# Splitting the first slabs, moving softplus to GpSimd and re-staging the attention of a decoder trunk on eight cores

## What was changed

The first two slabs are loaded in two pieces, 256 columns first and the other 768 after the second input block; VectorE splits the two small pieces, and the first products take the passes in another order. The last three products with all ones (the window sums) are divided: two before the second tile's last passes, one after. All of softplus but its first steps and its reciprocal goes to GpSimd. `k_squares_hi(3)` on ScalarE goes ahead of the square root of the recurrence's third part. In the attention there are four buffers of turned weights, the turned halves rotate over banks 4, 5 and 7, VectorE copies the second half for five of the nine units, the sigmoids of units 5, 7 and 8 are divided into halves, the mixed values are in two parts around the turning of unit 7, and the last logits move ahead of the turning of units 4 and 5.

```diff
+PIECE = 2 * P
...
+        first = PIECE if n < FIRST_SLABS else 0
+        sp.dma_start(self.raw[:, n % RING, first:D], self.slabs[n][:, first:D]).then_inc(self.loaded[n % RING], 16)
+    def load_piece(self, sp, n):
+        sp.dma_start(self.raw[:, n, 0:PIECE], self.slabs[n][:, 0:PIECE]).then_inc(self.piece_in[n], 16)
+    def split_piece(self, dve, n):
+        dve.wait_ge(self.piece_in[n], 16)
+        dve.tensor_copy(self.hi[:, n, 0:PIECE], self.raw[:, n, 0:PIECE]).then_inc(self.piece_hi, 1)
+        dve.wait_ge(self.piece_hi, n + 1)
+        dve.tensor_tensor(self.lo[:, n, 0:PIECE], self.raw[:, n, 0:PIECE], self.hi[:, n, 0:PIECE].bitcast(F32),
+                          ALU.subtract).then_inc(self.piece_lo, 1)
...
-TURNS = [("T", 0), ("T", 1), ("L", 4), ("O", 0), ("T", 2), ("T", 3), ("L", 6), ("O", 1), ("T", 4), ("T", 5), ("L", 7),
-         ("O", 2), ("T", 6), ("O", 3), ("T", 7), ("T", 8), ("small", 0), ("O", 4)]
+TURNED_BY_DVE = (0, 1, 4, 5, 8)
+MIXED_FIRST = 4
+TURNS = [("T", 0), ("T", 1), ("L", 4), ("O", 0), ("T", 2), ("T", 3), ("L", 6), ("O", 1), ("L", 7), ("T", 4), ("T", 5),
+         ("T", 6), ("O", 2), ("mixed", 0), ("T", 7), ("mixed", 1), ("T", 8), ("O", 4), ("small", 0)]
...
-                banks.give(("T", UNIT_ORDER[i], part), (4, 5, 7)[part])
+                banks.give(("T", UNIT_ORDER[i], part), (4, 5, 7)[turned % 3])
+                turned += 1
...
-            banks.give((kind, i), 3 if kind == "small" else 6 + i % 2)
+            banks.give((kind, i), 3 if kind == "small" else 6)
...
-            (wt,) = tensors(s, ("weights_by_key", [P, 2, TOK * P], F32))
+            (wt,) = tensors(s, ("weights_by_key", [P, SLOTS, TOK * P], F32))
...
+                    order = [(j, s) for j in range(2) for s in range(3)] if last else [(0, 0), (0, 1), (1, 0), (1, 1), (0, 2),
+                                                                                       (1, 2)]
...
+                        if last and (j, s) == (1, 0):
+                            window_sums(0, 2)
...
+                window_sums(2, 3)
...
             lru_decay(2)
+            k_squares_hi(3)
             lru_root(2)
             head_scales("ks", 2)
-            k_squares_hi(3)
...
             sigmoids(4)
-            sigmoids(5)
+            sigmoids(5, (0,))
             turned(2)
+            sigmoids(5, (1,))
             turned(3)
             sigmoids(6)
+            sigmoids(7, (0,))
             turned(4)
             turned(5)
-            sigmoids(7)
+            sigmoids(7, (1,))
+            sigmoids(8, (0,))
             turned(6)
-            sigmoids(8)
+            sigmoids(8, (1,))
             turned(7)
             turned(8)
...
+            def softplus():
+                pool.wait_ge(reciprocal_ready, 1)
+                o.did(pool.tensor_tensor(s, ex, s2, ALU.mult))
...
+                for c in (13, 11, 9, 7, 5, 3, 1):
+                    o.after()
+                    o.did(pool.tensor_tensor(p, p, s2, ALU.mult))
+                    o.after()
+                    o.did(pool.tensor_scalar(p, p, 1.0 / c, None, ALU.add))
...
             pool.tensor_copy(by_head_r[:, :], by_head[:, :]).then_inc(by_head_ready, 1)
+            softplus()
             w.split_lo_pool(pool, 6)
...
+            def turned(step):
+                key = ("T", UNIT_ORDER[step], 1)
+                banks.wait_filled(dve, key)
+                if step >= SLOTS:
+                    banks.wait_filled(dve, ("O", GROUP_OF[step - SLOTS]))
+                banks.take(dve.tensor_copy(wt[:, step % SLOTS, 512:1024], banks.out(key)), key)
...
             for step in range(SLOTS):
                 weights(step)
+            turned(0)
+            turned(1)
             weights(4)
             weights(5)
             output(0)
             weights(6)
             output(1)
+            turned(4)
+            turned(5)
             weights(7)
             output(2)
             weights(8)
             output(3)
+            turned(8)
+            output(4)
             small_output()
-            output(4)
```

More of the change, by code:

```diff
@@ L146, in __init__ @@
             sem(n) for n in ("slab_hi_ready", "slab_lo_ready_dve", "slab_lo_ready_pool", "slab_of_tile_used"))
+        self.piece_in = [sem(f"first_piece{n}_in") for n in range(FIRST_SLABS)]
+        self.piece_hi, self.piece_lo = sem("first_piece_hi"), sem("first_piece_lo")
         self.last_use = slab_uses()
@@ L193, in split_hi @@
                 self.wait_used(act, n - RING)
-            act.activation(self.hi[:, r, :], self.raw[:, r, :], ACT.Copy).then_inc(self.hi_ready, 1)
+            first = PIECE if n < FIRST_SLABS else 0
+            act.activation(self.hi[:, r, first:D], self.raw[:, r, first:D], ACT.Copy).then_inc(self.hi_ready, 1)
             self.next["act"] = n + 1
@@ L200, in _split_lo @@
             eng.wait_ge(self.hi_ready, n + 1)
-            part = slice(0, D) if n < FIRST_SLABS else cols
+            part = slice(PIECE, D) if n < FIRST_SLABS else cols
             eng.tensor_tensor(self.lo[:, r, part], self.raw[:, r, part], self.hi[:, r, part].bitcast(F32), ALU.subtract
@@ L299, in bank_plan @@
                 ring += 1
+    turned = 0
     for kind, i in TURNS:
@@ L473, in _ @@
                 if k == 0:
+                    w.load_piece(sp, 0)
+                    w.load_piece(sp, 1)
+                elif k == 1:
                     w.load(sp, 0)
@@ L543, in first_x @@
                     pe.wait_ge(xw_hi, k + 1)
[L544 to L558, removed]
@@ L560, in window_sums @@
-            def window_sums():
+                    last = k == KT - 1
+                    order = [(j, s) for j in range(2) for s in range(3)] if last else [(0, 0), (0, 1), (1, 0), (1, 1), (0, 2),
+                                                                                       (1, 2)]
+                    for j, s in order:
+                        wt_, part = passes(j, k)[s]
+                        if k == 0 and s == 0:
+                            pe.wait_ge(w.piece_hi, j + 1)
+                        elif k == 0 and s == 1:
+                            pe.wait_ge(w.piece_lo, j + 1)
+                        elif k == 2 and s == 0:
+                            pe.wait_ge(w.hi_ready, j + 1)
+                        elif k == 2 and s == 1:
+                            w.ready(pe, j)
+                        elif j == 0 and s == 2:
+                            pe.wait_ge(xw_lo, k + 1)
+                        if last and (j, s) == (1, 0):
+                            window_sums(0, 2)
+                        for c, (a, b) in enumerate(CUT):
+                            mm = pe.matmul(banks.out(("x", j, c))[:, 0:b - a], wt_, xw[:, k, part, a:b],
+                                           start=k == 0 and s == 0, stop=last and s == 2)
+                            if last and s == 2:
+                                banks.fill(mm, ("x", j, c))
@@ L561, in window_sums @@
+                window_sums(2, 3)
+            def window_sums(first, end):
                 pe.wait_ge(const_in, 16 * 4)
                 pe.wait_ge(sq_added, KT - 1)
-                for c, (a, b) in enumerate(CUT):
+                for c, (a, b) in list(enumerate(CUT))[first:end]:
                     banks.wait_free(pe, ("sum", c))
@@ L713, in values @@
                 for step in steps:
-                    for part in range(3 if UNIT_ORDER[step] == HEADS else 2):
+                    for part in range(2):
                         banks.wait_read(pe, ("T", UNIT_ORDER[step], part))
@@ L719, in values, with mixed_values @@
                         banks.wait_read(pe, ("v", t, 0))
[L720 to L733, removed]
+                for t in range(KT):
+                    for step in steps:
+                        u = UNIT_ORDER[step]
+                        b = (u % 2) * HD
+                        mm = pe.matmul(banks.out(key)[b:b + HD, 0:P], v_tok[:, t, u * HD:(u + 1) * HD],
+                                       wt[:, step % SLOTS, t * P:(t + 1) * P], start=t == 0, stop=t == KT - 1,
+                                       skip_group_check=True)
+                banks.fill(mm, key)
+            def mixed_values(half):
+                (step,), key = VALUE_GROUPS[3], ("O", 3)
+                if half == 0:
+                    for part in range(3):
+                        banks.wait_read(pe, ("T", HEADS, part))
+                    banks.wait_free(pe, key)
+                    pe.wait_ge(v_pages_in, 16)
+                for t in range(MIXED_FIRST) if half == 0 else range(MIXED_FIRST, TOK):
                     for part, source in enumerate((v_pages, v_tok)):
@@ L738, in values @@
                             mm = pe.matmul(banks.out(key)[c * BLOCK:(c + 1) * BLOCK, part * P:(part + 1) * P],
-                                           wt[:, at_, first:first + BLOCK], cached[:, c * P:(c + 1) * P],
+                                           wt[:, step % SLOTS, first:first + BLOCK], cached[:, c * P:(c + 1) * P],
```

(66 more changed lines are left out.)

22 lines of the change are left out of this document (13 added, 9 removed).

## The program it belongs to

```python
def sb_attend(q, k, v, bias, q_pos, k_pos):
    z = (jnp.einsum('bqhd,bkhd->bhqk', q, k).astype(jnp.float32) * (HD_A ** -0.5)
         + bias.astype(jnp.float32)[None, :, None, None])
    causal = k_pos[None, :] < q_pos[:, None]
    log_keep = jnp.where(causal, jax.nn.log_sigmoid(-z), 0.0)
    log_after = lax.cumsum(log_keep, axis=3, reverse=True) - log_keep
    w = jnp.where(causal, jnp.exp(jax.nn.log_sigmoid(z) + log_after), 0.0)
    return jnp.einsum('bhqk,bkhd->bqhd', w.astype(v.dtype), v)

def even_mixer(xn, h0, conv_buf, attend, w_in, gq, gk, sb_bias, w_conv, b_conv, w_r, b_r, w_i, b_i, lam, w_out):
    proj = xn @ w_in                       # xn is the RMS-normalised input
    q, k, v, xb, gb = jnp.split(proj, [W_A, 2 * W_A, 3 * W_A, 3 * W_A + W_B], axis=-1)
    ...                                    # q and k are RMS-normalised per head
    o_a = attend(q, k, v, sb_bias).reshape(b, t, W_A)
    xc, new_buf = causal_dwconv(xb, conv_buf, w_conv, b_conv)
    h, h_last = rglru(xc, h0, w_r, b_r, w_i, b_i, lam)   # log_a = -8 * r * softplus(-lam)
    o_b = h * jax.nn.gelu(gb)
    out = jnp.concatenate([o_a, o_b], axis=-1) @ w_out
```

## Baseline

| quantity | value |
|---|---|
| time, median of 3 runs (lowest to highest) | 571.13 us (570.37 to 571.21) |
| profiled execution: its own time, span of the slowest core | 570.7 us, 568.8 us |
| spans of the eight cores | 565.8 to 568.8 us |
| PE (TensorE matmul) busy | 546.7 us, 96% |
| DVE (VectorE), ACT (ScalarE), POOL (GpSimd) busy | 237.9, 224.2, 80.4 us |
| chain that ended last, by engine | PE 80%, ACT 6%, DVE 4%, issue 3%, DMA 2%, POOL 1% |
| PE waiting for DVE at L575 (first bank of the third x tile) | 0.7 us |
| PE waiting for ACT at L725 (values of a pair of heads) | 0.8 us |
| granted TensorE clock in the 40 slices, in tenths | 8 or 9 throughout |

### One profiled run, no edit

How to read it: one execution, slowest core, us unless ns; L and a number is a source line. 1 busy time by engine, 2 the same in 40 slices (tenths; PEclk the granted TensorE clock), 3 DMA queues, 4 the chain that set the end, 5 groups by cost and what they waited for, 6 DMA issues and landing times.

```text
span 568.8 us, 10597 instructions; the slowest of 8 cores (565.8 to 568.8 us)
## 1 busy us (share of the span) xinstructions
PE 546.7 (96%) x4349; PEld 516.1 (91%) x4349; DVE 237.9 (42%) x543; ACT 224.2 (39%) x386; POOL 80.4 (14%) x152
## 2 busy tenths in 40 slices
PE   2999999999999988999999999999999999999998
PEld 2988998988686747999999999999999999999998
DVE  2989573865446475133333320011722333333000
ACT  4953628689698465242212210132424222221000
POOL 0040222232121000111111110000011111111000
PEclk9999999999899999999999999999999999999999
DMA  8933012140566499998998888887779998888850
GB/s 218 323 122 112 2 37 75 38 158 29 222 244 235 141 274 326 290 333 274 265 292 271 285 279 281 288 281 260 233 224 268 300 318 303 284 279 277 281 172 16
DMA packets 37968, 126.72 MB, mean 223 GB/s; under 512 B 4640, under 2 KB 7968, under 8 KB 37408
## 3 DMA queue, kind: packets, MB, share of 16 engines
q1 hardware_dynamic: 37632, 121.85, 65.9%
q0 software_dynamic: 288, 4.19, 1.9%
HBM read 119.00 MB, written 7.02 MB: 222 GB/s over the span
## 4 chain that ended last, share of the span: by engine, by line
PE 80%; ACT 6%; DVE 4%; issue 3%; SPq 3%; DMA 2%; POOL 1%; ACTq 0%; DVEq 0%; POOLq 0%
PE psum L761 58%; PE psum L575 7%; PE psum L614 7%; DMA slab_raw<-slabs 2%; PE psum L659 1%; SPq L472 1%; PE psum L725 1%; PE psum L708 1%; ACT lru_i L890 1%; SPq L481 1%; ACT weights_by_key L1043 1%; PE psum L738 1%; PE psum L696 1%; DVE xc_then_h L1299 1%; PE psum L629 1%
## 5 line engine op out<-in xcount | busy, mean ns | idle before, releaser
L761 PE MATMUL psum<-xn_a,slab_whole 128*128 128x138 f32 (+1 forms) x1536 | 181.8, 281 | 0.0
L761 PEld LDWEIGHTS psum<-xn_a,slab_whole 128*128 128x128 f32 x1536 | 181.4, 190 | 0.0
L761 PE MATMUL psum<-hidden,slab_whole 128*128 128x138 f32 x768 | 90.6, 281 | 0.0
L761 PEld LDWEIGHTS psum<-hidden,slab_whole 128*128 128x128 f32 x768 | 90.4, 190 | 0.0
L575 PE MATMUL psum<-xn_window_split,slab_hi 128*128 128x344 f32 (+1 forms) x288 | 69.6, 321 | 0.7 <-DVE xb_padded L1279 0.7
L1091 ACT ACTIVATE gate_conv<-gate_padded,params 128x142 f32<-128x142 f32 x48 | 24.3, 505 | 95.6 <-DVE gate_padded L1538 95.6
L1525 DVE TENSOR_TENSOR x_residual<-x_residual,psum 128x138 f32<-128x138 f32 (+1 forms) x32 | 9.6, 299 | 106.4 <-PE psum L761 106.4
L1535 DVE TENSOR_TENSOR gate_padded<-psum,rms_scale_own 128x132 f32<-128x132 f32 (+1 forms) x48 | 14.2, 295 | 92.3 <-PE psum L761 87.1
L575 PEld LDWEIGHTS psum<-xn_window_split,slab_hi 128*128 128x128 f32 x288 | 50.3, 189 | 2.0 <-issue 1.1
L575 PE MATMUL psum<-xn_window_split,slab_lo 128*128 128x344 f32 (+1 forms) x144 | 46.3, 322 | 0.0
L614 PE MATMUL psum<-slab_hi,xn_window_split 128*128 128x512 f32 x128 | 42.8, 409 | 0.0
(11 more groups left out here) (201 smaller groups left out, 683.3 us busy)
## 6 DMA issues: line engine op xcount, KB each, us to landing
slab_whole<-slabs SPq DMA_DIRECT2D x176, 512.0 KB, 4.9
slab_raw<-slabs SPq DMA_DIRECT2D x20, 512.0 KB, 5.0
x_window<-x SPq DMA_DIRECT2D x8, 517.0 KB, 12.0
k_pages_of_sequence<-slab_raw SPq DMA_DIRECT2D x1, 2048.0 KB, 7.0
v_pages_of_sequence<-slab_raw SPq DMA_DIRECT2D x1, 2048.0 KB, 7.6
k_pages<-k_pages_of_sequence SPq DMA_DIRECT2D x1, 2048.0 KB, 9.7
v_pages<-v_pages_of_sequence SPq DMA_DIRECT2D x1, 2048.0 KB, 13.6
out_cv<-v_tokens_odd SPq DMA_DIRECT2D x2, 512.0 KB, 7.1
```

The costliest lines, as they stand in the source:

```text
L761: mm = pe.matmul(out[:, first:T], w.whole_block(n + r, k), src[:, r * KT + k, first:T], start=start and r == 0 and i == 0, stop=stop and last)
```

## Forecast, written ahead of the run

TensorE, busy 96% of the span and carrying 80% of the chain that ended last, was taken as the bound; 2.5 + 2.5 + 2.6 = 7.6 us off 571.1 us gave 563.5 us, range 560.0 to 567.0.

## Timing with the edit

Faster: a run takes 0.99% less time than it did.

| | before | after |
|---|---|---|
| time, median | 571.17 us | 564.96 us (564.76 to 566.26, 4 runs) |
| ratio | | 0.9901, 95% interval 0.9875 to 0.9928 |
| span of the slowest core in the profiled execution | 568.8 us | 563.2 us |
| spans of the eight cores | 565.8 to 568.8 us | 559.6 to 563.2 us |

The time lies inside the range of the prediction, 1.5 us over its likeliest case. Disturbed executions, some per cent longer than the rest, are left out of every ratio and of the times told of the experiments; here it is one of the kernel before, of 619.53 us, without which its median is 571.13 us.

What follows compares the result with a forecast made beforehand.

Steps and rivals of the forecast that it cites:

- Start: Ahead of the third x tile: TensorE loses waits of about 0.8 us (first slab), 1.0 us (window sums), 0.7 us (x tile), together 2.5 us.
- Key sums: At the last key sums: squares start some 6 us earlier, all 2.5 us of TensorE's wait go, the later root fits its slack.
- Attention: In the attention: 2.6 us gained of 4.7 us of waits for turned weights and pairs of heads; chain from last logits unchanged.
- The strongest way to no gain: Added GpSimd and VectorE work makes TensorE wait for slabs, gates, logits; time near 571.5 us; chances same 0.04, slower 0.05.

## Review

### Why the prediction was right on the time, and where its steps failed

The forecast was 563.5 us (560.0 to 567.0), made of 2.5 us at the start, 2.5 us at the last key sums and 2.6 us in the attention. Measured were 564.96 us, a gain of 6.2 us by the medians and 5.7 us by the ratio. The main cause of that gain is the start: TensorE's first product no longer waits until a whole slab is split, and the waits at the window sums and at the third x tile are gone. With the part of the change at the start alone the kernel took 568.52 us instead of 571.45 us, a gain of 3.0 us (ratio 0.9947, 0.9931 to 0.9964) and about half of the whole. The rest was gained at the last key sums (0.67 us) and right behind them, where TensorE's granted clock had fallen before the change and did not after it (1.57 us on the slowest cores). The attention gave the slowest core nothing. In the profiled executions the slowest cores are 5.9 us apart at the first logits and 5.6 us at the end.

**Start: mechanism right, size right within the spread (2.5 us forecast; 3.0 us measured alone, 2.1 to 3.9 us by the interval).** The first product waited for the split of a whole slab, and with a piece of a quarter it waits for the input block alone. It moved from 2.31 us (median of the cores) to 1.21 us behind the start of that block's scaling, so 1.1 us; on the slowest cores it was 0.8 us, as forecast. The 1.0 us of the window sums went (28.08 to 27.02 us up to the third x tile, 27.28 us with the start alone), and the 0.7 us for VectorE's evacuation of the x tile as well, since softplus was no longer ahead of it. Nothing of it was given back: with this part alone the wait for GpSimd at the last key sums stayed at up to 3.3 us.

**Key sums: the step failed.** The prediction put all of the wait of 2.5 us for GpSimd down as gained, because the squares could be ready 6 us sooner, and expected the square root of the recurrence, which becomes 1.05 us later, to fit into its slack. The squares were ready, 5.9 us before their use, but there was no such slack: the same product needs a free bank too, and VectorE empties that bank late, behind the recurrence that waits for the root. On the slowest core of the kernel before, GpSimd's low part of the squares and VectorE's four copies out of the gate banks (start us, us, engine, line, operation):

```profile
140.66 2.55 POOL L1149 TENSOR_TENSOR k_squares_split<-head_scale,k_squares_split 128x1034 fp32r<-128x1034 f32 x1 [8.99 <-ACT k_squares_split L923]
141.25 0.93 DVE L1392 TENSOR_TENSOR lru_gate_own<-psum,rms_scale_window 128x140 f32<-128x140 f32 x4
```

The first of these copies, the one that the product needs, ended at 141.55 us, and GpSimd's part at 143.21 us. So the next condition was met only some 1.6 us ahead of the one that was removed, and no more than that could be gained. The move of the squares then made the copies 0.94 us later, and 0.67 us was left. The wait changed its releaser from GpSimd (up to 3.3 us) to VectorE (0.8 to 2.7 us), and the stretch up to the key sums lost 0.67 us, seen by undoing that move alone (104.08 instead of 103.41 us). With VectorE emptying the gate tiles earlier, inside the recurrence, the wait vanished and the stretch fell to 100.6 us, which shows the bank as the cause; 1.4 us of that came back as a wait for VectorE's last convolution.

**What saved that step was a second price of the wait, which the prediction did not see.** Where TensorE stood still long before these sums, its granted clock fell behind them (0.57 over 4 us on the slowest core before), and 28.0 us went by to the first logits instead of 26.5 us. This happened on five of eight cores before and on two of eight after. On the slowest core it is 1.57 us of the gain, more than the wait's own 0.67 us. A part of this is luck: the slowest core after the change stood still for only 0.95 us there, having waited for slabs earlier (0.9 us in its list of waits); on four others it was 2.6 us, and the clock fell on two of these; and in a kernel that differs from the whole change only behind this place, in later loads of eight weight slabs, it fell on four of eight cores.

**Attention: the count was a little low for the work and blind to what came back.** The prediction counted 2.6 of 4.7 us of waits, and held the chain from the last logits over sigmoids, scan and turning to be as long as before. The stage became some 3 us shorter, 32.0 to 32.2 us on the three cores where TensorE ran without a pause, against 35.1 to 35.5 us on such cores before; the waits for turned weights fell from 4.7 to 1.8 us. On the other five it paused in the middle of the mixed values, and on four of these once more later, without any semaphore, at instructions 2750 and 3006 of its stream. These are fetches of its program: 256 instructions lie between them, a packet of 16,384 bytes on the instruction queue comes with each, and on the whole the later the packet, the longer the pause (none at 19.4 to 19.9 us behind the first turning, 1.15 to 2.62 us at 23.0 to 24.2 us). With the new order TensorE gets there 24 us behind the first turning instead of 27 us, while twelve slabs are being loaded. With eight of these slabs held back the pauses shrank to at most 0.7 us and the stage took 32.0 to 32.7 us on all cores. Since the metric is the slowest core, and that was one with pauses of 2.3 and 0.9 us, the attention gave it nothing: 35.36 us before, 35.72 us after.

The Trainium skill, page "Runtime: NRT & Kernel Launch", section "Instruction fetch mechanics", says that an engine's program is refilled in blocks of 16 KiB, 256 instructions, ahead of its use, and that crossing a block is mostly hidden. The trace agrees with the blocks. It differs on the hiding: here a crossing took up to 2.6 us, while the slabs were loading.

**The strongest way to no gain did not come.** The fear was that the additions on GpSimd and VectorE would make TensorE wait anew for slabs, gates and logits. They brought no wait for the splits of slabs and none for the logits. A new wait for VectorE did arise at the gate banks, but it was shorter than the one that it replaced.

That the time came out near the forecast is luck in part. On the slowest cores of the profiled executions the three terms came to 3.7, 2.2 and -0.4 us, against 2.5, 2.5 and 2.6 us in the forecast. With the pauses the attention fell 3.0 us short; the start made up 1.2 us of it, 0.9 us of which is the earlier scaling of the first input block on that core; and the clock made up most of what was missing at the key sums. Not settled is why the packet comes late on some cores and not on others of one execution, and why with the squares put back the time was 2.9 us behind the whole change, of which the move itself explains 0.67 us and the clock behind it 1.5 us.

### What to carry to other kernels

Before a wait is booked as gained, look up when each of the other conditions of that instruction was met, the free bank among them: the second-latest is all that removing the latest can give, and less if the change delays it. Count a longer standstill of TensorE with the fall of the clock that may follow it, not by itself. When work is moved forward into a time in which the DMA queues are full, look for pauses without a semaphore at fixed places of the stream, on every core and not on the slowest alone, and hold back loads that are not needed yet.

### What the runs showed of the hardware

- A fetch of TensorE's own program can come late: packets of 16,384 bytes, 256 instructions apart, with pauses of 0.3 to 3.1 us in the kernels with the new attention, on five or six of eight cores as long as all slabs were loaded early. With eight slabs held back, two pauses of 0.3 and 0.7 us were left.
- The clock behind the standstill at the last key sums, in 48 cores of six traces: after 0.8 to 1.8 us without work it fell on none of 12, after 1.9 to 2.9 us on 12 of 17, after 3.0 us and more on 17 of 19. Where it fell, the stretch behind took about 1.5 us more (28.0 instead of 26.5 us), and on some cores 2.5 to 2.8 us. With no standstill, in the kernel with the gate tiles emptied earlier, it fell on none of 8. It also fell behind the pauses in the attention, on 7 of the 10 cores of five traces with a pause of 2.2 to 3.1 us and on none with a shorter one; there the stage took 35.8 to 36.7 us.
